# A hybrid SSD, attention and expert block: V, Q and K projected first, attention between halves of the convolved groups, the output projection between the SSD's chunks

## What was changed

- The order of the input projection becomes V, Q and K, xbc, z. The first V group starts when the first token tile is normed, turned and split, not when all four are. The norm's gain is loaded as one row and spread by a matmul.
- The 16 attention units run after Q and K; after the scores of each unit TensorE does half of an xbc group (12 matmuls). A unit's maxima are taken by one instruction for both score maps, and the weighing is one pass over the weights, not two; the division by the first sum is put off to the norm of o.
- The SSD chunks come last, between the z groups and the parts of the output projection. A part is one token tile by half of the output columns. Its attention rows use hi/lo parts with three products (oT and the gained weights are split first), its SSD rows stay plain float32 straight from the loaded weights.
- The ring of raw input chunks has 3 slots, not 4. The first expert's weights: up chunk 3 and down chunk 3 are loaded during the SSD, all others after the last part of the output projection. Before, the eight up chunks were loaded during the input projection, and the four down chunks after the output projection.
- The biases' split, the loads of the router, the gains and p, and several places in SBUF and PSUM move with it. In the tail the load of the final gain comes after two of the four loads of expert rows.

```diff
-    IN_CHUNKS, IN_RING = 12, 4
-    IN_PARTS = 3
-    OUT_SLOT = 8
+    IN_CHUNKS, IN_RING = 12, 3
+    IN_PARTS, PART_SLOT = 3, 4
+    O_SLOT = 3
...
-        N_PROJ_CH = CT
-        G_Z = CT
-        G_QK = G_Z + NT
-        G_V = G_QK + 2 * AH
-        N_GROUPS = G_V + NT
-        Z_CHUNKS, V_CHUNKS = (4, 5), (10, 11)
-        G_IN = [2 * m + 2 for m in range(4)] + [G_QK] * 2 + [G_QK + 2 * m + 2 for m in range(4)] + [N_GROUPS] * 2
-        PER_CHUNK = (N_GROUPS - G_QK) // NT
+        G_V, G_QK, G_XBC, G_Z, N_GROUPS = 0, NT, NT + 2 * AH, NT + 2 * AH + CT, 2 * NT + 2 * AH + CT
+        V_CHUNKS, QK_CHUNK, XBC_CHUNK, Z_CHUNKS = (0, 1), 2, 6, (10, 11)
+        O_BANK = (1, 0, 0, 1)
+        G_IN = [G_QK] * 2 + [G_QK + 2 * m + 2 for m in range(8)] + [N_GROUPS] * 2
...
-            for k in range(UP_CHUNKS):
-                if k < IN_RING:
-                    sp.wait_ge(in_lo_ready, IN_CHUNKS - IN_RING + k + 1)
-                else:
-                    sp.wait_ge(projected, G_IN[9] if k < IN_RING + 2 else N_GROUPS)
-                load_up(0, k)
+            def load_out(c):
+                at = (KD // 2 + 2 * c) % KD
+                sp.dma_start(ring[:, OUT_RAW[c], :].rearrange("p (f n) -> p f n", f=2),
+                             w_out_v[:, at:at + 2, :]).then_inc(quarter_loaded[c], 16)
+            for c in range(3):
+                sp.wait_ge(in_lo_ready, IN_CHUNKS - IN_RING + c + 1)
+                load_out(c)
             sp.wait_ge(projected, N_GROUPS)
-            for c in range(4):
-                load_dense(OUT_SLOT + c, w_out_v, WCOL * c)
-            sp.wait_ge(mix_turned, NT)
-            sp.dma_start(wrt, w_router.rearrange("o (k p) e -> p (o k) e", p=P)).then_inc(router_loaded, 16)
-            sp.dma_start(gffn, g_ffn.to_broadcast([P, D])).then_inc(gain_loaded, 16)
-            sp.wait_ge(attended, UNITS)
+            load_out(3)
             for q in range(PIECES):
                 rows = slice(q * E, (q + 1) * E)
                 sp.dma_start(bias_rows[rows, 0:2 * D], b_up[0]).then_inc(bias_rows_loaded, 16)
                 sp.dma_start(bias_rows[rows, 2 * D:3 * D], b_down[0]).then_inc(bias_rows_loaded, 16)
+            load_down(0, 3)
+            sp.wait_ge(mix_turned, NT)
+            load_up(0, O_SLOT)
+            sp.wait_ge(mix_turned, NT + 2)
+            sp.dma_start(gffn, g_ffn.to_broadcast([P, D])).then_inc(gain_loaded, 16)
+            sp.wait_ge(mix_turned, NT + 3)
+            sp.dma_start(wrt, w_router.rearrange("o (k p) e -> p (o k) e", p=P)).then_inc(router_loaded, 16)
...
+            sp.wait_ge(mixed, 2 * NT)
+            for k in (0, 1, 2, 4):
+                load_up(0, k)
+            store_hn(NT - 1)
+            for k in (5, 6, 7):
+                load_up(0, k)
+            load_down(0, 0)
+            sp.wait_ge(bias_ready, 1)
+            load_down(0, 1)
+            load_down(0, 2)
...
+            exp_unit(0)
+            for u in range(UNITS):
+                if u + 1 < UNITS:
+                    exp_unit(u + 1)
+                copy_w(u)
+                if u % AH == 2 and u > AH:
+                    square_o(u // AH - 1)
+                elif u % AH == 3 and u < UNITS - 1:
+                    split_in(IN_PARTS + QK_CHUNK + AH + u // AH)
+            for half in range(2):
+                act.wait_ge(conv_done, AH * (half + 1))
+                nc.scalar.activation(xbcT[:, half * AH:(half + 1) * AH, :], xbcT[:, half * AH:(half + 1) * AH, :],
+                                     ACT.Silu).then_inc(conv_silu, 1)
...
+            turn_rows(0, 0)
+            turn_rows(0, 1)
+            project(G_V)
+            turn_rows(0, 2)
+            project(G_V + 1)
+            turn_rows(0, 3)
+            project(G_V + 2)
+            project(G_V + 3)
+            for g in range(G_QK, G_QK + 2):
                 project(g)
             pe.wait_ge(wdt_lo_ready, 1)
             for k in range(KD):
                 for part, (w, h) in enumerate(((wdt_hi, h_hi), (wdt_lo, h_hi), (wdt_hi, h_lo))):
-                    last = mm(ps[0:NH, 2, :], w[:, k, :], h[:, k, :], start=(k == 0 and part == 0), stop=(k == KD - 1 and part == 2))
+                    last = mm(ps[0:NH, 6, :], w[:, k, :], h[:, k, :], start=(k == 0 and part == 0), stop=(k == KD - 1 and part == 2))
             last.then_inc(dt_by_head, 1)
-            project(G_Z)
+            for g in range(G_QK + 2, G_QK + 4):
+                project(g)
...
+            def project_half(n):
+                project(G_XBC + n // 2, range(n % 2 * KD // 2, (n % 2 + 1) * KD // 2))
+            project_half(0)
+            pe.wait_ge(proj_copied, G_XBC)
+            score(0)
+            score(1)
+            for u in range(UNITS):
+                if u + 2 < UNITS:
+                    score(u + 2)
+                if u + 1 < 2 * CT:
+                    project_half(u + 1)
+                turn_w(u)
+                if u:
+                    attend(u - 1)
+            attend(UNITS - 1)
...
-            g = G_QK
-            for c in range(NT):
-                ssd_turn(c)
-                for _ in range(PER_CHUNK - 1):
-                    project(g)
-                    g += 1
-                ssd_sum(c)
-                project(g)
-                g += 1
...
+            def turn_y(c):
+                pe.wait_ge(y_ssd_ready, c + 1)
+                if c == 0:
+                    pe.wait_ge(mix_copied, NT - 1)
+                else:
+                    pe.wait_ge(mixed_added, 2 * c - 1)
+                for t in range(XT):
+                    last = nc.tensor.transpose(ps[:, c % 2, t * P:(t + 1) * P], zs[:, c, t * P:(t + 1) * P], ident[:])
+                last.then_inc(mix_turned, 1)
+            def mix(j, h):
+                if h == 0:
+                    pe.wait_ge(mix_copied, NT)
+                    if j >= 1:
+                        pe.wait_ge(mixed_added, 2 * j)
+                if j + h:
+                    pe.wait_ge(mix_hi_ready, NT + j + h)
+                bank = ps[:, (j + h + 1) % 2, :]
+                for c in range(2):
+                    if j == 0 and h == 0:
+                        pe.wait_ge(out_lo_ready, c + 1)
+                    for f in range(2):
+                        x_hi, x_lo = [x[:, 2 * c + f, j * P:(j + 1) * P] for x in oT]
+                        w_hi, w_lo = [w[:, f * D + h * BANK:f * D + (h + 1) * BANK] for w in (out_hi[c], out_lo[c])]
+                        for part, (x, w) in enumerate(((x_hi, w_hi), (x_lo, w_hi), (x_hi, w_lo))):
+                            mm(bank, x, w, start=(c == 0 and f == 0 and part == 0), stop=False)
+                pe.wait_ge(mix_hi_ready, NT + j + 1)
+                for c in range(2, 4):
+                    if j == 0 and h == 0:
+                        pe.wait_ge(quarter_loaded[c], 16)
+                    for f in range(2):
+                        last = mm(bank, yT[:, 2 * (c - 2) + f, j * P:(j + 1) * P],
+                                  ring[:, OUT_RAW[c], f * D + h * BANK:f * D + (h + 1) * BANK], start=False, stop=(c == 3 and f == 1))
+                last.then_inc(mixed, 1)
+            project(G_Z)
+            ssd_turn(0)
+            project(G_Z + 1)
+            ssd_sum(0)
+            project(G_Z + 2)
             turn_o(0)
             turn_o(1)
-            for j in range(NT):
-                pe.wait_ge(mix_copied, NT + j + 1)
-                if j >= 2:
-                    pe.wait_ge(mixed_added, j - 1)
-                last = project_mix(j, range(XT if j == 0 else 0, KD))
-                last.then_inc(mixed, 1)
-                if j == 0:
-                    turn_o(2)
-                    turn_o(3)
-                if j >= 1:
-                    turn_rows(1, j - 1)
+            ssd_turn(1)
+            project(G_Z + 3)
+            turn_o(2)
+            turn_o(3)
+            turn_y(0)
+            ssd_sum(1)
+            mix(0, 0)
+            ssd_turn(2)
+            mix(0, 1)
+            turn_y(1)
+            ssd_sum(2)
+            mix(1, 0)
+            ssd_turn(3)
+            mix(1, 1)
+            turn_y(2)
+            ssd_sum(3)
+            mix(2, 0)
+            mix(2, 1)
+            turn_y(3)
+            turn_rows(1, 0)
+            mix(3, 0)
+            turn_rows(1, 1)
+            mix(3, 1)
...
+            def max_unit(u):
+                b = u // AH
+                nk = (b + 1) * P
+                dve.wait_ge(scored, u + 1)
+                s = ps[:, 2 + 2 * (u % 2):4 + 2 * (u % 2), :]
+                link(v.tensor_tensor(s[:, :, b * P:nk], s[:, :, b * P:nk], attmask[:].unsqueeze(1).to_broadcast([P, 2, P]), ALU.add))
+                if u >= 2:
+                    dve.wait_ge(weighed, u - 1)
+                v.tensor_reduce(out=att_s[:, u % 2, 0:2], in_=s[:, :, 0:nk], axis=AX, op=ALU.max, negate=True).then_inc(maxed, 1)
+            def weigh(u):
+                nk = (u // AH + 1) * P
+                a = att_s[:, u % 2, :]
+                dve.wait_ge(expd, 2 * u + 2)
```

(212 more changed lines are left out.)

491 lines of the change are left out of this document (195 added, 296 removed).

## The program it belongs to

```python
def reference(x, p, g_mix, w_in, ..., w_out, g_ffn, w_router, ..., g_final):
    h = rms_norm(x, g_mix[i], NORM_EPS)
    proj = h @ w_in[i]                      # 1024 -> z 512, xbc 1024, dt 8, q 512, k 512, v 512
    y_ssd = ssd_mixer(z, xbc, dt, ...)      # conv of 4 taps, silu, 4 chunks of 128 tokens with a carried state
    y_att = diff_attn_mixer(q, k, v, ...)   # 4 heads x 2 score maps, causal; rms_norm(o, subln_w) * (1 - lam_init)
    x = x + jnp.concatenate([y_ssd, y_att], axis=-1) @ w_out[i]
    x = x + moe_ffn(rms_norm(x, g_ffn[i], NORM_EPS), w_router[i], ...)
    gate = jax.nn.sigmoid(rms_norm(x, g_ple[i], NORM_EPS) @ w_ple_gate[i])
    x = x + (p[i] @ w_ple_proj[i]) * gate
    return rms_norm(x, g_final, NORM_EPS)
```

## The kernel as it stood

| | |
|---|---|
| time, median of 3 runs | 1440.34 us (1438.43 to 1440.76) |
| profiled execution | 1439.79 us, span 1438.0 us |
| mean granted TensorE clock | 0.972 |
| busy PE, DVE, ACT, POOL | 1319.9, 475.7, 262.9, 101.7 us |
| DMA | 460.72 MB, mean 320 GB/s |

### Its profile

How to read it: one execution, slowest core, us unless ns; L and a number is a source line. 1 busy time by engine, 2 the same in 40 slices (tenths; PEclk the granted TensorE clock), 3 DMA queues, 4 the chain that set the end, 5 groups by cost and what they waited for, 6 DMA issues and landing times.

```text
span 1438.0 us, 19622 instructions
## 1 busy us (share of the span) xinstructions
PE 1319.9 (92%) x7316; PEld 590.7 (41%) x7316; DVE 475.7 (33%) x1171; ACT 262.9 (18%) x427; POOL 101.7 (7%) x122
## 2 busy tenths in 40 slices
PE   4999986996999999979899999999999999999986
PEld 3877873883333333322222223223222223323365
DVE  5636668445932112112111112121111211211266
ACT  4242345330101001000000001000000100000345
POOL 1000000000000100001000000011000000100000
PEclk8999998997999999999999999999999999999998
DMA  7412232205999999999999999999999999999851
GB/s 206 146 59 88 118 124 70 62 30 191 372 383 385 418 415 416 417 408 417 417 417 417 416 417 418 417 418 417 416 415 416 416 419 415 417 413 414 306 232 59
DMA packets 108283, 460.72 MB, mean 320 GB/s; under 512 B 19040, under 2 KB 31992, under 8 KB 74992
## 3 DMA queue, kind: packets, MB, share of 16 engines
q1 hardware_dynamic: 101376, 442.81, 77.2%
q0 software_dynamic: 6720, 16.80, 3.0%
q10 hardware_dynamic: 144, 0.52, 0.1%
HBM read 449.99 MB, written 14.68 MB: 323 GB/s over the span
## 4 chain that ended last, share of the span: by engine, by line
PE 63%; DMA 21%; DVE 8%; SPq 4%; ACT 3%; issue 1%; POOL 0%; DVEq 0%; POOLq 0%; ACTq 0%
PE ps L1313 43%; DMA ring<-in_w_up_dram 19%; PE ps L1074 7%; PE ps L1221 4%; SPq L505 2%; PE ps L1291 2%; DMA ring<-in_w_down_dram 2%; SPq L497 2%; PE ps L1426 1%; DVE att_s L1683 1%; DVE in_lo L1501 1%; PE ps L1130 1%; DVE xres L2002 1%; PE ps L1041 1%; ACT in_hi L737 1%
## 5 line engine op out<-in xcount | busy, mean ns | idle before, releaser
L1313 PE MATMUL ps<-ring,qkT 128*64 128x512 f32 (+1 forms) x2944 | 587.1, 599 | 36.2 <-DMA ring<-in_w_up_dram 35.7
L1313 PEld LDWEIGHTS ps<-ring,qkT 128*64 128x64 f32 (+1 forms) x2944 | 163.4, 129 | 419.5 <-issue 332.6
L1313 PE MATMUL ps<-ring,xbcT 128*64 128x512 f32 (+1 forms) x1856 | 296.3, 510 | 3.7 <-DMA ring<-in_w_down_dram 3.7
L1784 DVE TENSOR_SCALAR qkT<-ps 128x512 f32<-128x512 f32 (+2 forms) x32 | 26.4, 825 | 512.7 <-PE ps L1313 512.7
L1313 PEld LDWEIGHTS ps<-ring,xbcT 128*64 128x64 f32 (+1 forms) x1856 | 90.9, 125 | 186.7 <-issue 163.9
L675 POOL DMA_INDIRECT y_rows<-zs,scatter_idx x46 | 46.6, 1012 | 871.4 <-ACT zs L916 450.1
L902 ACT ACTIVATE qkT<-ps 128x512 f32<-128x512 f32 (+2 forms) x33 | 23.3, 707 | 356.8 <-PE ps L1291 356.8
L1739 DVE TENSOR_REDUCE slot_tok<-ps 128x1 f32<-128x2 f32 (+1 forms) x34 | 5.5, 161 | 226.3 <-PE ps L1285 226.3
L907 ACT ACTIVATE xbcT<-ps 128x512 f32<-128x512 f32 (+2 forms) x32 | 22.5, 704 | 304.9 <-PE ps L1291 304.9
L665 POOL DMA_INDIRECT zs<-hn_rows,gather_idx x48 | 49.8, 1037 | 383.8 <-issue 349.8
L916 ACT ACTIVATE zs<-ps 128x512 f32<-128x512 f32 (+2 forms) x32 | 22.5, 704 | 272.0 <-PE ps L1313 264.0
(11 more groups left out here) (348 smaller groups left out, 1181.9 us busy)
## 6 DMA issues: line engine op xcount, KB each, us to landing
ring<-in_w_up_dram SPq DMA_DIRECT2D x256, 1024.0 KB, 20.5
ring<-in_w_down_dram SPq DMA_DIRECT2D x128, 1024.0 KB, 24.6
ring<-in_w_in_dram SPq DMA_DIRECT2D x12, 1024.0 KB, 10.4
ring<-y_rows SPq DMA_DIRECT2D x3, 2048.0 KB, 8.3
ring<-in_w_out_dram SPq DMA_DIRECT2D x4, 1024.0 KB, 12.4
ring<-in_w_ple_gate_dram SPq DMA_DIRECT2D x4, 1024.0 KB, 10.6
xres<-in_x_dram SPq DMA_DIRECT2D x4, 512.0 KB, 6.8
hn_rows<-work SPq DMA_DIRECT2D x4, 512.0 KB, 2.6
```

The costliest lines, as they stand in the source:

```text
L1313: last = mm(ps[p * g.rows:(p + 1) * g.rows, bank, 0:n], stationary, moving[:, p * n:(p + 1) * n], start=start, stop=stop, skip_group_check ...
L1784: v.tensor_scalar(gate, ps[:, 0:banks, 0:BANK:2], SWIGLU_LIMIT, None, ALU.min).then_inc(gate_clamped, 1)
```

## Expected

Ahead of the experts TensorE was taken as the limit, except while it waits for late weight splits and in attention, where VectorE leads. The terms 17 + 7 + 7 + 6 - 14 gave 23 us, so 1417 us, range 1402 to 1432.

## Timing with the edit

Faster: a run takes 1.5% less time than it did.

The changed kernel takes 1415.99 us (median of 4 runs, 1415.42 to 1418.88) against 1439.38 us before (4 runs): ratio 0.9847, 95% interval 0.9835 to 0.986, which is 22 us less by the ratio and 23.4 by the medians. The profiled execution has a span of 1414.0 us against 1438.0.

A forecast was written before the change was run, and what follows sets the result against it.

The forecast's parts named there:

- Filling attention: xbc groups (44 us) and attention (about 55 us) interleaved take 80 to 84 us together, giving back 17 us.
- the two engines taking turns: In filled attention TensorE and VectorE alternate, VectorE having about 37 us of attention, 25 of convolution and 7 of splits.
- The earlier start: The first projection group starts on one token tile and not at 27.41 us, worth 7 us.
- mostly at half clock: At the first projection group, the 7 us won by starting earlier are mostly time at half clock.
- The stall near 120 us: Around 104 to 127 us TensorE waits for late weight splits; this stall goes, worth 7 us.
- The output projection in three products: Attention rows of the output projection in three products take 22 us for 27.6, saving 6 us.
- The SSD behind the projections: SSD chunks lose the Q, K and V groups that covered them: 3 to 5 us per chunk, 14 us lost.
- The late expert loads: Expert weights loaded after the output projection, 10 MB in about 26 us at 399 GB/s, just fit ahead of the first expert.
- The expert loop unchanged: In the expert loop, the expert stream itself only moves earlier.

## Review

### Why the prediction was right in its sum and wrong in some of its steps

The forecast was 1417 us as a sum of five terms: 17 us from filling attention with the xbc groups, 7 from an earlier start, 7 from a stall that goes, 6 from the output projection, less 14 for the SSD. The kernel took 1415.99 us, inside the range of 1402 to 1432. The direction and the main mechanism held. The closeness of the sum is in part luck: the first two terms were 6 to 7 us too small, the output projection about 9 to 10 us too large with the wrong sign, and the stall that was to go was a part of the SSD and moved with it.

**The main cause.** Three parts of the change make all of the gain: the xbc groups between the attention units, the lighter work of VectorE in a unit, and the first group on one token tile. With all three undone the kernel took 1446.83 us, ratio 1.0065 to the kernel before, while the changed kernel has 0.9847. Undone one by one they cost 12.1, 9.8 and 9.1 us, each uncertain by about 3. So the gain of 22 us is 31 us from these three, less about 9 us (7 to 12) that the rest of the change costs.

**Filling attention, 17 us forecast, about 21 measured for what it held.** The forecast put groups and attention together at 80 to 84 us, and they took 78.3. Its 17 us held two causes in one. With the xbc groups put back in one piece ahead of attention the kernel took 12.1 us more, 8.7 of them in the stretch itself: the filler. With two maxima instructions and two weighing passes put back, and the filler kept, it took 9.8 us more, 8.8 in the stretch: the lighter units. With both undone, and the late start as well, the stretch was 99.7 us, 21.4 more. What the single term hid is that the lighter units also shorten attention without a filler: alone it took 43.3 us with them, 56.1 without them, and 55.4 in the kernel before. The forecast also had the two engines taking turns. In fact they overlap for most of the stretch: TensorE was busy 75.6 us of 78.3 and VectorE 67.4. That VectorE still holds the stretch back was right, since 10.9 us more of its work lengthened the stretch by 8.8.

VectorE's costs show where the lighter unit comes from. Changed kernel, attention with its filler, then the kernel before, attention (line, engine, operation, shapes, count, busy us, mean ns, idle before):

```profile
L1701 DVE TENSOR_REDUCE att_s<-ps 128x2 f32<-128x256 f32 (+3 forms) x16 | 13.2, 824 | 0.6
...
L1698 DVE TENSOR_TENSOR ps<-ps,attmask 128x256 f32<-128x256 f32 x16 | 6.8, 425 | 0.1
```

```profile
L1683 DVE TENSOR_REDUCE att_s<-ps 128x1 f32<-128x128 f32 (+3 forms) x32 | 15.7, 491 | 1.1
L1682 DVE TENSOR_TENSOR ps<-ps,attmask 128x128 f32<-128x128 f32 x32 | 9.3, 292 | 2.7 <-PE ps L1172 2.5
...
L1694 DVE TENSOR_SCALAR work<-work,att_s 128x128 f32<-128x128 f32 (+3 forms) x16 | 6.2, 387 | 0.6
```

The same elements in half as many instructions take 13.2 + 6.8 = 20.0 us instead of 25.0, and the weighing pass of 6.2 us is gone: 11.2 us. The Trainium skill, "VectorE: DVE Perf Modes", section on the TRN2 errata, states for operations that read SBUF a fixed cost per instruction whatever its size, and gives (N + 151) / 0.96 ns for a float32 tensor_tensor; for N = 2048 that is 2291 ns, and the weight splits of this trace measure 2290 ns. The mask additions read PSUM, and the trace has them on the same line: 292 ns for 128 columns and 425 for 256, where the formula gives 291 and 424.

**The earlier start, 7 us forecast, 9.1 measured.** The first group starts 11.5 us earlier than in the kernel before, at 15.9 instead of 27.4 us. With the start put back to all four tiles the first group began 11.9 us later, the delay was 9.9 us by the small dt group that follows the first six groups, and 9.1 us in the end time. The forecast expected the time that is won to be mostly at half clock. That was so for a small part: the first eight matmuls of the early start come 0.43 us apart, the later ones 0.23, which loses 1.7 us, and the late start loses 2.4 us in the same way with eleven. The Trainium skill, "TensorE: Matmul & The Clock Gate", section "What's actually happening", says that the throttled state is the default and activity releases it; the trace agrees, since with the late start the granted clock was 0.50 from 20 to 30 us, with TensorE busy for only 4.3 of those 10 us, and 0.86 in the next 10, with TensorE busy throughout.

**The stall near 120 us, 7 us forecast, not gained.** The forecast read it as TensorE waiting for late weight splits. In the kernel before, TensorE waits there for the decay of the first SSD chunk, which VectorE makes behind 4.5 us of splits. Its wait, then the chain of that kernel with the same products of the next chunk as the last row:

```profile
PE ps L1130 <- DVE work L1633: 3.0, 1, 3.0
```

```profile
109.54 4.50 DVE in_lo L1501 x2
...
121.45 0.70 DVE work L1633
122.19 3.67 PE ps L1130 x16
...
147.64 1.73 PE ps L1130 x16
```

The changed kernel has the same stall where its first SSD chunk now stands:

```profile
180.21 2.25 DVE out_lo L1734
...
189.03 0.70 DVE work L1784
189.78 3.68 PE ps L1238 x16
```

TensorE waits 5.6 us there instead of 3.0, and the same sixteen products again take 3.7 us, with a granted clock of 0.84 and then 0.65 around them. So the step that failed is "the stall goes": it belonged to the SSD and moved with it. A smaller stall stands at the start of attention. There a weight split of 2.3 us is ahead of the first mask on VectorE, TensorE waits 2.6 us for the exponential, and the next half group takes 5.4 us where the following ones take 3.0.

**The output projection in three products, 6 us forecast, sign wrong.** TensorE does save: 2.76 against 3.43 us for each of eight parts, 5.4 us. But the operands must be split on VectorE, which leads at the beginning of the SSD: 2.25 us of the first weight split stand on the chain ahead of the first SSD chunk, and TensorE waits 4.2 us for a split of the attention rows. With the attention rows in plain float32 the kernel took 1412.53 us, 4.2 us less (ratio 0.9818 against 0.9847), where a saving of 5.4 us would have made it slower by as much. In the traces it is 4.9 us ahead at the end of the output projection. Of these, 2.7 us lie in this part of the kernel; the other 2.2 us go with a higher granted clock at the start of attention (1.00 against 0.52 from 100 to 105 us), which this edit does not touch. The forecast priced the products and left out what makes their operands.

**The SSD behind the projections, 14 us forecast, about right once the stall is booked to it.** With the three parts undone the remaining change costs 9.4 us. Taking 2.7 to 4.2 us off for the split operands leaves 5 to 7 us for the SSD's new place, its stall and the next point together, where the forecast had 14 - 7 = 7. The traces show waits of 8.7 us for the decay and 4.2 us for the split rows, and granted clocks of 0.84, 0.65 and 0.87 around them. The parts were not separated further.

**The late expert loads, forecast to fit.** They fit for the weights but not for the gather: 10 MB fill the DMA engines (share 1.01, 415 GB/s from 310 to 320 us) as the first expert's rows are fetched, which takes 6.5 us and ends last. With three down chunks loaded after it, the first expert's matmuls began 2.6 us earlier. The end time moved by 0.9 to 1.8 us, within its uncertainty.

**The expert loop unchanged** was right: with the tail it took 1087.0 us before, 1086.7 after.

### What to carry to other kernels

When a change both fills a stage and makes it lighter, price the two apart. Attention alone went from 55.4 to 43.3 us by its lighter units, and the filler was worth 9 to 12 us beside them. A cheaper form of a matmul that needs its operands split by another engine has to be charged for the split where that engine leads: here 5.4 us of TensorE cost more than they gave. Before a stall is counted as gone, find the instruction that TensorE waits for: if the change moves that instruction, the stall may move with it. When a large bulk load is moved late, look for the small gather that now queues behind it. And look for the first matmul of a stage in the engine's own timeline, since the chain can leave out the half that nothing waited for.

### What the runs showed of the hardware

Two engines that are both above 85% busy in a stretch (75.6 and 67.4 of 78.3 us) are still coupled: 11 us more on VectorE (the two maxima and the second pass) lengthened the stretch by 8.8 us and the kernel by 9.8, although TensorE alone looked like the limit.

The granted clock after one and the same wait can differ, though the program up to that point is the same. At the start of attention TensorE waits 2.6 us in the changed kernel, in the one with plain float32 rows and in the one with later down chunks. From 100 to 105 us the granted clock was then 0.52, 1.00 and 0.66, and the next half group took 5.4, 3.0 and 4.5 us. None of these edits touches that place, and what decides it stays open. So a difference of 2 us between two single traces can come from the clock alone.
